# Expert rows through scratch rows in device memory instead of selection matmuls

### What does this kernel compute?

```python
def moe_swiglu(xn, w_router, wg, wu, wd):
    xt = xn.reshape(b * s, d)                       # 256 x 1024
    logits = (xt @ w_router).astype(jnp.float32)
    top_val, top_idx = lax.top_k(logits, TOP_K)     # 2 of 8
    top_w = jax.nn.softmax(top_val, axis=-1)
    gate = jnp.sum(jax.nn.one_hot(top_idx, N_EXPERTS) * top_w[..., None], axis=1)
    y = jnp.zeros_like(xt)
    for e in range(N_EXPERTS):                      # wg, wu: 1024 x 3584, wd: 3584 x 1024
        y = y + gate[:, e:e + 1] * swiglu(xt, wg[e], wu[e], wd[e])
    return y.reshape(b, s, d)

h = h + moe_swiglu(rmsnorm(h, ffn_norm_odd), w_router, w_exp_gate, w_exp_up, w_exp_down)
return rmsnorm(h, final_norm_g)
```

### What was edited?

Two scratch tensors in device memory, `xs` and `ys`, each have 2048 rows of 1024 float32: 256 rows for every expert. Row 256*e + r is for the token with place r in expert e (`place`).

- When attention ends, POOL fills both with zeros from a blank tile (two transfers of 8.4 MB each). The blank lies in `vrow`, so DVE waits for the fill (`xs_blank`) ahead of the mLSTM norm, where it writes `vrow`.
- DVE makes the rows with the gain already applied (`xn` again, from the gain `ffno_g` spread over all partitions), two operations of 128 x 1024. POOL scatters them: four indirect transfers of 128 rows.
- Segment 0's slots still come by matmul (`gather_first`), without waiting for the table of crowded experts. For each later segment SP loads 128 rows (0.5 MB) into `xrow` after the first block of the segment before it, and PE transposes them (8 transposes). ACT and DVE split them right from PSUM; `gained`, `pick_w`, `spread`, `combine` and `add_back` go.
- The eighth segment's end gathers for the ninth as for any other.
- ACT stores each segment's `y_seg` (0.5 MB) to `ys` by its own DMA queue.
- After the last store POOL gathers each token's two result rows into `raw` (four indirect transfers of 128 rows), and DVE adds them, weighted, to `h` (four operations of 128 x 1024).
- In the router `chosen` is made ahead of the weights, in two operations; shares and the second slot table go.

```diff
+        ffno_g = qk[:, 4:8, :].rearrange("p a t -> p (a t)")
...
+        xrow = xn[:, 0, :]
+        blank = vrow[:, :, :, :].rearrange("p i h c -> p (i h c)")[:, 0:D]
+        back = raw[:, 0:2, :].rearrange("p r (c d) -> p r c d", c=2)
+
+        xs = nc.dram_tensor("xs", (NE * ROWS, D), F32).ap()
+        ys = nc.dram_tensor("ys", (NE * ROWS, D), F32).ap()
...
+                def block(it):
                     for k, (kind, a) in enumerate([("g", 0), ("g", 1), ("u", 0), ("u", 1)]):
                         one(FIRST + k, kind, a, it + 1, it)
                     for a in range(2):
                         one(FIRST + 4 + a, "d", a, it, it)
+
+                block(0)
+                next_rows(seg)
+                with sp.Fori(1, NEB - 1) as it:
+                    block(it)
                 for a in range(2):
                     one(LAST + a, "d", a, NEB - 1, 0)
 
+            def next_rows(seg):
+
+                sp.wait_ge(table_ok, 1)
+                sp.wait_ge(xs_in, 64)
+                sp.wait_ge(gathered, seg * 2 + 2)
+                base = sp.value_load(base_i[0:1, bass.ds(seg + 1, 1)], min_val=0, max_val=NE * ROWS - P)
+                sp.dma_start(xrow, xs[bass.ds(base, P), :]).then_inc(xrow_in, 16)
...
-            pool.wait_ge(h_ok, 12)
+            pool.wait_ge(o_done, 2 * NPAIR)
+            done(pool.memset(blank, 0.0))
+            for scratch in (xs, ys):
+                pool.dma_start(scratch.rearrange("(a p) d -> p a d", p=P),
+                               blank.unsqueeze(1).to_broadcast([P, NE * ROWS // P, D])).then_inc(xs_blank, 16)
+            pool.wait_ge(hss_ok, 8)
+            pool.dma_start(ffno_g, bass.AP(tensor=ffn_norm_odd.tensor, offset=0,
+                                           ap=[[0, P], [1, D]])).then_inc(ffno_in, 16)
             pool.dma_start(final_g, bass.AP(tensor=final_norm_g.tensor, offset=0,
                                             ap=[[0, P], [1, D]])).then_inc(final_in, 16)
+            pool.wait_ge(xs_blank, 32)
+            pool.wait_ge(xg_ok, 2)
+            pool.wait_ge(place_ok, 1)
+            for i in range(TT):
+                for c in range(2):
+                    pool.indirect_dma_start(xs, bass.IndirectOffsetOnAxis(ap=place[:, c, i:i + 1], axis=0),
+                                            xn[:, i, :], None).then_inc(xs_in, 16)
+            pool.wait_ge(table_ok, 1)
+            n_over = pool.value_load(over_i[0:1, 3:4], min_val=0, max_val=3)
+            pool.wait_ge(y_kept, n_over * 16 + 16 * (NE + 1))
+            pool.sem_inc(all_kept, 1)
+            pool.wait_ge(all_kept, 1)
+            for i in range(TT):
+                for c in range(2):
+                    pool.indirect_dma_start(back[:, i, c, :], None, ys,
+                                            bass.IndirectOffsetOnAxis(ap=place[:, c, i:i + 1], axis=0)).then_inc(back_in[i], 16)
...
-            def seg_gather_hi(g):
+            def seg_gather_hi(n):
                 for b in range(2):
-                    act.wait_ge(gain_ok, g + (b + 1))
-                    act.activation(slots_hi[:, 4 * b:4 * b + 4, :], gained[:, b, :].rearrange("p (k t) -> p k t", t=P),
+                    act.wait_ge(gathered, n * 2 + (b + 1))
+                    act.activation(slots_hi[:, 4 * b:4 * b + 4, :], ps[:, 5 + b, :].rearrange("p (k t) -> p k t", t=P),
                                    ACT.Copy).then_inc(ghi_ok, 1)
 
-            def segment(seg, main):
+            def segment(seg, main, base):
                 for r in (3, FIRST, FIRST + 1):
                     seg_hi(r, seg)
                 act.wait_ge(used, chunk_no(FIRST, seg))
                 act.wait_ge(e_h, seg * NEB + 1)
                 act.activation(g_act, ps[:, 0, :], ACT.Silu).then_inc(e_silu, 1)
-                act.wait_ge(pickw_tr, seg + 1)
-                act.activation(spread[:, :, :], ps[:, 7, 0:T].rearrange("p (i t) -> p i t", i=TT), ACT.Copy).then_inc(spread_ok, 1)
...
+                act.wait_ge(y_kept, seg * 16 + 16)
                 act.activation(y_seg.rearrange("p (a n) -> p a n", a=2), ps[:, 3:5, :], ACT.Copy).then_inc(y_out, 1)
                 if main:
                     with act.If(seg < NE - 1):
                         seg_hi(PER_EXP + 2, seg)
-
-            seg_gather_hi(G_EXP)
+                act.wait_ge(y_out, seg + 2)
+                act.dma_start(ys[bass.ds(base, P), :], y_seg).then_inc(y_kept, 16)
...
+            dve.wait_ge(xs_blank, 32)
...
+            dve.wait_ge(ffno_in, 16)
+            for i in range(TT):
+                dve.scalar_tensor_tensor(out=xn[:, i, :], in0=h[:, i, :], scalar=rstd[:, 3, i:i + 1],
+                                         in1=ffno_g, op0=ALU.mult, op1=ALU.mult).then_inc(xg_ok, 1)
...
+            link(dve.tensor_tensor(picked[:, :, :, :],
+                                   slot_no[:, 0:8].unsqueeze(1).unsqueeze(1).to_broadcast([P, 2, TT, 8]),
+                                   tops.unsqueeze(3).to_broadcast([P, 2, TT, 8]), ALU.is_equal))
+            dve.tensor_tensor(chosen[:, :, :], picked[:, 0, :, :], picked[:, 1, :, :], ALU.add).then_inc(r_d, 1)
             lo_upto(C_EXP + 3)
             dve.wait_ge(r_a, 1)
             link(dve.tensor_scalar(pair_d[:, :], pair_e[:, :], 1.0, None, ALU.add))
             link(dve.reciprocal(pair_w1[:, :], pair_d[:, :]))
-            link(dve.tensor_tensor(pair_w2[:, :], pair_e[:, :], pair_w1[:, :], ALU.mult))
+            dve.tensor_tensor(pair_w2[:, :], pair_e[:, :], pair_w1[:, :], ALU.mult)
+            dve.wait_ge(rank_mm, 1)
+            ranks = ps[:, 7, 16:32].rearrange("p (i e) -> p i e", i=TT)
+            link(dve.scalar_tensor_tensor(out=slot0[:, :].unsqueeze(2), in0=chosen[:, :, 0:1], scalar=-FAR,
+                                          in1=ranks[:, :, 0:1], op0=ALU.mult, op1=ALU.add))
+            link(dve.tensor_scalar(slot0[:, :], slot0[:, :], FAR, None, ALU.add))
             for i in range(TT):
-                dve.tensor_scalar(chosen1[:, i, :], slot_no[:, 0:8], top2_f[:, i, 0:1], None, ALU.is_equal)
-                link(dve.tensor_scalar(chosen2[:, i, :], slot_no[:, 0:8], top2_f[:, i, 1:2], None, ALU.is_equal))
-                link(dve.tensor_scalar(share1[:, i, :], chosen1[:, i, :], pair_w1[:, i:i + 1], None, ALU.mult))
-                link(dve.scalar_tensor_tensor(out=share[:, i, 0:8], in0=chosen2[:, i, :], scalar=pair_w2[:, i:i + 1],
-                                              in1=share1[:, i, :], op0=ALU.mult, op1=ALU.add))
-            dve.tensor_tensor(chosen[:, :, :], chosen1[:, :, :], chosen2[:, :, :], ALU.add).then_inc(r_d, 1)
-            dve.wait_ge(rank_mm, 1)
-            link(dve.memset(slot_of[:, :, 8:9], FAR))
-            for i in range(TT):
-                link(dve.scalar_tensor_tensor(out=slot_of[:, i, 0:8], in0=chosen[:, i, :], scalar=-FAR,
-                                              in1=ps[:, 7, 16 + 8 * i:24 + 8 * i], op0=ALU.mult, op1=ALU.add))
-            link(dve.tensor_scalar(slot_of[:, :, 0:8], slot_of[:, :, 0:8], FAR, None, ALU.add))
-            link(dve.tensor_scalar(slot_of2[:, :, :], slot_of[:, :, :], -float(P), None, ALU.add))
+                ins = dve.tensor_scalar(pick[:, i, :], slot_no[:, :], slot0[:, i:i + 1], None, ALU.is_equal)
+            ins.then_inc(pick_ok, 1)
+            link(dve.tensor_tensor(rank_of[:, :, :, :], picked[:, :, :, :],
+                                   ranks.unsqueeze(1).to_broadcast([P, 2, TT, 8]), ALU.mult))
+            link(dve.tensor_reduce(rank[:, :, :], rank_of[:, :, :, :], AX.X, ALU.add))
+            link(dve.scalar_tensor_tensor(out=place_f[:, :, :], in0=tops, scalar=float(ROWS), in1=rank[:, :, :],
+                                          op0=ALU.mult, op1=ALU.add))
+            dve.tensor_copy(place[:, :, :], place_f[:, :, :]).then_inc(place_ok, 1)
...
+            for i in range(TT):
+                dve.wait_ge(back_in[i], 32)
+                link(dve.scalar_tensor_tensor(out=h[:, i, :], in0=back[:, i, 0, :], scalar=pair_w1[:, i:i + 1],
+                                              in1=h[:, i, :], op0=ALU.mult, op1=ALU.add))
+                dve.scalar_tensor_tensor(out=h[:, i, :], in0=back[:, i, 1, :], scalar=pair_w2[:, i:i + 1],
+                                         in1=h[:, i, :], op0=ALU.mult, op1=ALU.add).then_inc(sum_ok, 1)
...
+            def gather(n):
+
+                pe.wait_ge(xrow_in, n * 16)
+                for k in range(KT):
+                    ins = pe.transpose(ps[:, 5 + k // 4, (k % 4) * P:(k % 4 + 1) * P], xrow[:, k * P:(k + 1) * P],
+                                       ident[:, :])
                     if k % 4 == 3:
...
-                if main:
-                    with pe.If(seg > 0):
-                        combine(seg, groups)
                 up(2, 1, 0, seg)
                 up(3, 1, 1, seg)
-                pe.wait_ge(pickw_ok, seg + 1)
-                pe.wait_ge(comb_add, seg * 4 + 5)
-                for i in range(TT):
```

(13 more changed lines are left out.)

141 lines of the change are left out of this document (59 added, 82 removed).

### What did one profiled run look like?

The page is one execution under the profiler, slowest core; times in us unless marked ns, Lnnn a source line. Parts: engine busy times, 40 slices in busy tenths (PEclk is TensorE's granted clock), DMA queues, the critical chain, the costliest instruction groups (busy, mean ns, idle before and its releaser), DMA issues.

```text
span 1763.4 us, 22351 instructions
## 1 busy us (share of the span) xinstructions
PE 1624.2 (92%) x8031; PEld 1347.2 (76%) x8031; DVE 1266.3 (72%) x971; ACT 1041.5 (59%) x807; POOL 18.2 (1%) x59
## 2 busy tenths in 40 slices
PE   6967899979875999999999999999999999998997
PEld 6945799968654788788788788788787787886785
DVE  4453545454564788888888888788788888887885
ACT  4364334443342677677677676676676676675774
POOL 2010000000000000000000000000000000000000
PEclk9979899989886999999999999999999999999999
DMA  9520455534222699899899899899899899996993
GB/s 317 174 72 24 155 181 189 190 119 144 96 90 90 236 365 352 302 365 347 303 363 343 328 367 335 313 367 339 312 365 341 312 365 323 333 361 232 344 367 122
DMA packets 213182, 469.26 MB, mean 266 GB/s; under 512 B 7344, under 2 KB 32000, under 8 KB 213152
## 3 DMA queue, kind: packets, MB, share of 16 engines
q1 hardware_dynamic: 212816, 468.24, 75.0%
q0 software_dynamic: 272, 0.59, 0.2%
q10 hardware_dynamic: 64, 0.02, 0.0%
HBM read 467.78 MB, written 1.05 MB: 266 GB/s over the span
## 4 chain that ended last, share of the span: by engine, by line
PE 88%; DVE 5%; ACT 3%; issue 2%; DMA 0%; DVEq 0%; POOL 0%; ACTq 0%
PE ps L1105 23%; PE ps L1107 23%; PE ps L1106 22%; PE ps L1111 4%; PE ps L1112 4%; PE ps L1113 4%; PE ps L1360 2%; PE ps L1430 2%; DVE w_lo L704 2%; PE ps L1376 2%; ACT w_hi L636 1%; PE ps L1281 1%; DVE xt_lo L739 1%; DVE gained L733 0%; DVE area_a L1027 0%
## 5 line engine op out<-in xcount | busy, mean ns | idle before, releaser
L704 DVE TENSOR_TENSOR w_lo<-raw,w_hi 128x2048 fp32r<-128x2048 f32 x443 | 1010.4, 2292 | 322.1 <-ACT w_hi L636 174.4
L636 ACT ACTIVATE w_hi<-raw 128x2048 fp32r<-128x2048 f32 x375 | 718.0, 1917 | 190.7 <-PE ps L1107 190.3
L1105 PE MATMUL ps<-w_lo,xt_hi 128*128 128x512 f32 x1168 | 470.0, 402 | 23.8 <-DVE area_a L1027 14.4
L1107 PE MATMUL ps<-w_hi,xt_lo 128*128 128x512 f32 x1168 | 460.9, 395 | 0.0
L1106 PE MATMUL ps<-w_hi,xt_hi 128*128 128x512 f32 x1168 | 460.0, 394 | 0.0
L1105 PEld LDWEIGHTS ps<-w_lo,xt_hi 128*128 128x128 f32 x1168 | 222.4, 190 | 75.6 <-DVE w_lo L704 18.8
L1107 PEld LDWEIGHTS ps<-w_hi,xt_lo 128*128 128x128 f32 x1168 | 222.3, 190 | 48.4
L1106 PEld LDWEIGHTS ps<-w_hi,xt_hi 128*128 128x128 f32 x1168 | 222.5, 191 | 47.0 <-issue 1.7
L1105 PE MATMUL ps<-w_lo,ffn_hi 128*128 128x512 f32 x592 | 235.0, 397 | 2.3 <-DVE ffn_lo L1031 1.7
L1107 PE MATMUL ps<-w_hi,ffn_lo 128*128 128x512 f32 x592 | 233.7, 395 | 0.0
L1106 PE MATMUL ps<-w_hi,ffn_hi 128*128 128x512 f32 x592 | 233.6, 395 | 0.0
(11 more groups left out here) (253 smaller groups left out, 905.7 us busy)
## 6 DMA issues: line engine op xcount, KB each, us to landing
raw<-in_w_exp_gate_dram SPq DMA_DIRECT2D x126, 1024.0 KB, 6.8
raw<-in_w_exp_up_dram SPq DMA_DIRECT2D x126, 1024.0 KB, 7.0
raw<-in_w_exp_down_dram SPq DMA_DIRECT2D x126, 1024.0 KB, 6.3
raw<-in_w_in_attn_dram SPq DMA_DIRECT2D x12, 1024.0 KB, 12.1
raw<-in_w_in_mlstm_dram SPq DMA_DIRECT2D x12, 1024.0 KB, 5.1
raw<-in_w_dense_gate_dram SPq DMA_DIRECT2D x11, 1024.0 KB, 5.3
raw<-in_w_dense_up_dram SPq DMA_DIRECT2D x11, 1024.0 KB, 5.4
raw<-in_w_dense_down_dram SPq DMA_DIRECT2D x11, 1024.0 KB, 4.9
```

The lines of the kernel that those rows point to most:

```text
L636: act.activation(w_hi[:, split_slot(c), :], raw[:, raw_slot(c), :], ACT.Copy).then_inc(hi_made, 1)
L704: dve.tensor_tensor(w_lo[:, split_slot(c), :], raw[:, raw_slot(c), :], w_hi[:, split_slot(c), :].bitcast(F32), ALU.subtract).then_inc(lo_m ...
L1105: pe.matmul(out, hi_l, wl, start=start, stop=False, skip_group_check=True)
L1107: return pe.matmul(out, lo_l, wh, start=False, stop=stop, skip_group_check=True)
```

### How long did it take before?

| | |
|---|---|
| Time, three runs | 1763.89, 1764.75, 1765.58 us; median 1764.75 |
| Span of the profiled execution | 1763.4 us |
| PE busy | 1624.2 us (92%) |
| DVE, ACT, POOL busy | 1266.3, 1041.5, 18.2 us |
| Chain that ended last | PE 88%, DVE 5%, ACT 3%, issue 2% |
| Transfers | 469.26 MB, mean 266 GB/s |

### Faster or slower?

Faster: a run takes 2.8% less time than it did.

The changed kernel takes 1715.2 us (median of four runs, 1713.58 to 1716.77); the kernel before, measured alongside, 1764.3. The ratio is 0.972, 95% interval 0.971 to 0.974.

The account below looks back on a forecast made before the run. PE was taken as the bound, with transfers 3.9 to 5.3 us early. Terms of -31.5, -8.6, -6.6, +6.7 and 0 summed to -40.0, from 1764.75 to 1724.8 us; range 1713 to 1746, the forecast's own 1717 to 1733.

Parts of the forecast that it names:

- term 3: Router: early count beside the weight chunk, earlier gather, no `gained`; first up product 6.6 us earlier.
- the rival on the clock: Joints earn or lose stretches at 1.2 GHz, 1.6 us each: 13 us more (1738) or 11 less (1714); chance 0.10.
- term 1: Seven joints between segments 0 to 7: shorter way behind `turn_hidden`, no `combine`; net 4.5 us each, 31.5 gained.
- Term 2: From segment 7 to the ninth: `turn_hidden` to first up product 14.8 us instead of 23.4, gain 8.6.
- Term 4: End of the kernel: store, POOL's gathers and four additions cost 6.7 us more, 17 with the upper prices.
- the rival of a slow POOL: Indirect transfers at the upper prices at the end and at the scatter: 10 to 18 us more, 1735 to 1743; chance 0.09.
- Term 5: New transfers (fill, scatter, each segment's rows in and out) fit into the DMA's slack: 0 us.
- The rival with the highest chance: Transfers become the bound: segment mean of 350 GB/s gives 1751 us, 355 gives 1737; chance 0.17.
- The page that spoke against the change: Skill page's HBM limit, about 358 GB/s a core: a segment of 126.0 us, kernel some 3 us above the sum.

Follow-up runs that it names:

- e4: The changed kernel with each of the eight transposes at a segment's end made twice, the first time into an unused PSUM bank; 1715.4 us (0.973).
- e1: The kernel before with 64 unused bytes per partition ahead of `ffn_hi` and `ffn_lo`, nothing else; 1757.5 us (0.997).
- e3: The changed kernel with 64 unused bytes ahead of `xt_hi` and 64 ahead of `ffn_hi`; 1741.5 us (0.987).
- e10: The changed kernel with DVE's product for the first block's hidden rows ahead of the low half of the chunk before it; 1704.1 us (0.966).
- e8: The kernel before with `combine` and DVE's addition cut to 2 of 512 columns; 1738.7 us (0.985).
- e9: The kernel before with only the router's choice matrices and their sum moved ahead of the weight chunk; 1763.8 us (1.000).
- e6: The changed kernel with each segment's rows loaded once more into an unused tile (0.5 MB); 1714.5 us (0.972).
- e7: The changed kernel with each segment's rows loaded three times more into an unused tile (1.5 MB); 1715.2 us (0.972).
- e11: The changed kernel with a third scratch array of 8.4 MB filled with zeros behind the other two and waited for likewise; 1714.4 us (0.972).
- e5: The changed kernel with unused transposes of `ident` in PE's waits, 7 behind the gather and 14 ahead of each segment's first block; 1710.8 us (0.969).
- e2: The changed kernel with 64 more unused bytes ahead of `ffn_hi`; 1710.3 us (0.970).

### Why was the prediction right, and where its sum was off?

The direction, the bound (PE, not the transfers), the price at the end and the structure of the joints were right; the router's reason was not (term 3), and two gains had no term. That 1715.2 lies below the forecast's own range of 1717 to 1733 and inside the whole one is in part luck: it is near the 1714 of the rival on the clock, of which only half came true, and the rest comes from the place of tiles, which no term and no rival had. The seven periods gave 11.8 us more than term 1 and the part ahead of the router 3.9 more; terms 2 to 4, with the segments behind them, gave 5.7 less.

- *Term 1, -31.5, measured -43.3.* Its structure was nearly right: 4.84 us a joint for 4.5 (33.9 in all), by 3.93 to 2.37 behind `turn_hidden` (forecast 2.30) and 3.3 between there and the block. That the split and not the gather ends last there is shown by e4. Combine was priced at 3.03 less some 0.15 for a wait at chunk 2; that wait didn't come, and the product behind combine had taken 0.63 us, not 0.23. The wait at the block is 0.23 longer because the transposes of `pick_w` in front of it are gone, as the prediction had it. Two things were missing. The down products' pace, 0.66 a segment, 4.6 in all, comes from where new tiles push `ffn_hi` in memory (e1 to e3) and has nothing to do with routing. And the clock: I had it as a rival with 1.6 us a joint either way and took "as before" for the sum; it gave 4.8 back. (The rival's best case of 11 counts seven joints; by its own rows six pay, 9.6.) The size of a stretch was right, and its direction could not be told from the earlier trace rows: PE's waits per joint grew, and yet fewer joints lost clock. The wait at the block is the one that matters: e4 fills the other and two joints still lose, e10 keeps the other at 0.90 and shortens this one to 1.09, and none does. What else decides is open, since e8 has two slow joints where the kernel before has six, with this wait unchanged, and joints that are alike to 0.01 us differ within one run.
- *Term 2, -8.6, measured -7.1.* 16.34 us for 14.8. The copy begins at 8.26 as forecast; ACT then stands 2.76 us with the store's issue and the register loads where I took 1.3, and that is the miss; which of the two takes the time no run tells apart. And the prediction had no price for the clock here: 10 us at 1.2 GHz begin inside PE's wait, at about 1559, and reach 5 us into the ninth segment's products. Twelve of them take 0.43 us instead of 0.23. That costs 2.4 us, of which the place of the tiles gives 0.7 back: the ninth segment's +1.8.
- *Term 3, -6.6, measured -7.5, less 0.8 in the segment behind it.* The number was right for a reason of which e9 shows half to be void: the early count alone brings nothing. What is left as the cause is the early count together with a short way behind it, which no run has alone: the gather starts 3.99 us behind `ntop`, where e9 has 7.83, since DVE's four operations for `share` and the overflow's table no longer stand ahead of `area_c`. The clock's 1.2 us that I gave as coming back had the right sign; in e9 it takes the whole gain. In the changed kernel it is the stretch near 580, behind the first products, that makes the +0.8.
- *Term 4, +6.7, measured +9.2.* From the copy's start to the first gather's issue it is 4.7 us for 4.0. The issues are 1.24 to 1.29 us apart for 1.0; the first pair's rows are used at 1700.54, 6.5 us behind the first issue, for 5.0; then four additions of 1.28 with a reader behind them. Each unknown was a little above my value and far under my upper bound; the rival of a slow POOL (17) did not come.
- *Term 5, 0, measured 0.* Landing 7.2 at the median as in the earlier trace rows, while the fill made loads 17.6 instead of 5.4. e6, e7 and e11 add transfers in both places and lose nothing. The rival with the highest chance, transfers as the bound (0.17), is refuted: where it had a mean of 350 or 355 GB/s over a segment, a period at full clock has 371 in the first window above, the second has 358 because the clock makes it longer, and e7 has 379.
- *Not in the sum: -3.9 upstream of the router.* Some 0.75 are the down products of the dense part, 165.24 us from first to last for 165.99 (165.22 in e1, so again the place of the tiles). Most of the rest is chance of one execution: e4 to e7 and e10 have the changed kernel's code and places there and reach `ntop` between 556.24 and 557.72, not at 555.12, and e9, with those of the kernel before, reaches it at 556.75, not at 558.99.

The page that spoke against the change gave a core about 358 GB/s (the Trainium skill, DMA: Bandwidth & Descriptors, Specifications). This case's traces, with one core at work and no run with two, stand above it: 371 in the first whole period after, 379 in e7, 389 in the window of 54 us at the fill, where 16.8 of 21.0 MB are the fill's.

### What carries over to other kernels?

Before pricing a matmul taken off the path, look at what waits behind it and at the clock: time saved in front of a stretch of waiting can come back as products at 1.2 GHz (e9), and a wait made 0.75 us shorter can be worth twice that (e10). Compare the time from block to block in parts that a change does not touch; if it moved, new tiles have moved old ones, and a few unused bytes are worth an experiment. A round trip through device memory that has a whole segment for it costs nothing, but at the end of a program, where nothing covers it, this one (a store of 0.5 MB, then four gathers of 0.5 MB) cost 9 us more than the product it replaced.

### What did the runs show of the hardware?

- The pace of PE's products hangs on where the operand tiles start: 0.680 to 0.700 us a triple of 128x512 products for `ffn_hi` at four places 64 bytes apart. Between e3 and the changed kernel it makes most of 26 us, some 3 of which are the clock in two more periods.
- 379 GB/s over whole periods costs PE nothing, where 371 had looked like a ceiling.
- Behind a wait of PE of 1.6 to 1.8 us the granted clock falls to 1.2 GHz at some joints and not at others that are alike to 0.01 us: six of seven before, two in e8 with the same wait, three in the changed kernel, one in e2. Behind 1.09 us (e10) and behind filled waits (e5) it fell at none.
- Both fills are issued in 1.20 and 1.16 us by POOL and land 26.8 and 52.1 us later; a load beside them lands in up to 21.4 us.
- An indirect transfer of 128 rows holds POOL 0.93 to 1.02 us, with 0.3 us between two.
